# Feed-forward input stage: the four sums of hidden features on GpSimd, and each step's store issued behind the next weight load

**Profile.** The page is one execution under the profiler, slowest core; times in us unless marked ns, Lnnn a source line. Parts: engine busy times, 40 slices in busy tenths (PEclk is TensorE's granted clock), DMA queues, the critical chain, the costliest instruction groups (busy, mean ns, idle before and its releaser), DMA issues. The chain is left out here.

```text
span 2877.7 us, 39729 instructions
## 1 busy us (share of the span) xinstructions
PE 2514.2 (87%) x13948; PEld 2277.2 (79%) x13948; DVE 1902.5 (66%) x3630; ACT 1317.2 (46%) x2480; POOL 318.7 (11%) x346
## 2 busy tenths in 40 slices
PE   4999999994679977898877979589989997999998
PEld 4899989994557766888865858589989996888887
DVE  6689878975768877766634333477787774555464
ACT  4464434533568865464335033344454543333342
POOL 0110000005700002211103223000000000000000
PEclk7999999997789987987989989799999998999999
DMA  3353424337500012421336655455445456446464
GB/s 115 131 167 128 157 100 129 123 108 212 169 18 12 12 63 65 143 105 47 119 133 201 178 188 181 151 160 167 137 136 163 141 154 233 164 156 217 154 227 153
DMA packets 337120, 396.85 MB, mean 138 GB/s; under 512 B 28800, under 2 KB 274432, under 8 KB 331968
## 3 DMA queue, kind: packets, MB, share of 16 engines
q1 hardware_dynamic: 303408, 371.72, 40.3%
q10 hardware_dynamic: 33552, 23.04, 2.5%
HBM read 269.38 MB, written 124.55 MB: 137 GB/s over the span
## 5 line engine op out<-in xcount | busy, mean ns | idle before, releaser
L389 PE MATMUL proj_ps<-x_hi,win_hi 128*128 128x384 f32 x1064 | 362.4, 341 | 37.4 <-DVE win_lo L573 22.8
L2384 PE MATMUL ff_ps<-ffx_hi,w_hi 128*128 128x384 f32 x896 | 308.2, 344 | 66.5 <-DVE ff_both L2537 34.6
L389 PE MATMUL proj_ps<-x_hi,win_lo 128*128 128x384 f32 x1064 | 360.2, 338 | 0.0
L389 PE MATMUL proj_ps<-x_lo,win_hi 128*128 128x384 f32 x1064 | 360.1, 338 | 0.0
L2384 PE MATMUL ff_ps<-ffx_hi,w_lo 128*128 128x384 f32 x896 | 305.3, 341 | 0.0
L2384 PE MATMUL ff_ps<-ffx_lo,w_hi 128*128 128x384 f32 x896 | 305.2, 341 | 0.0
L2745 PE MATMUL y_ps<-w_hi,hid_hi 128*128 128x512 f32 x672 | 262.2, 390 | 21.5 <-DVE w_lo L2822 21.5
L2745 PE MATMUL y_ps<-w_hi,hid_lo 128*128 128x512 f32 x672 | 261.9, 390 | 0.0
L2745 PE MATMUL y_ps<-w_lo,hid_hi 128*128 128x512 f32 x672 | 261.9, 390 | 0.0
L389 PEld LDWEIGHTS proj_ps<-x_hi,win_hi 128*128 128x128 f32 x1064 | 203.2, 191 | 41.7 <-DVE x_lo L577 23.3
L2384 PEld LDWEIGHTS ff_ps<-ffx_hi,w_hi 128*128 128x128 f32 x896 | 172.8, 193 | 76.7 <-DVE w_lo L2455 47.3
(11 more groups left out here) (305 smaller groups left out, 5543.4 us busy)
## 6 DMA issues: line engine op xcount, KB each, us to landing
s_hq_s<-ff_stage SPq DMA_DIRECT2D x32, 1344.0 KB, 7.0
hid_raw<-s_hq_s SPq DMA_DIRECT2D x84, 512.0 KB, 4.2
win_raw<-in_w_in SPq DMA_DIRECT2D x38, 1024.0 KB, 5.4
w_raw<-in_w_ff_in SPq DMA_DIRECT2D x32, 1024.0 KB, 9.8
pack_in<-s_dn_s SPq DMA_DIRECT2D x24, 1024.0 KB, 7.1
w_raw<-in_w_ff_out SPq DMA_DIRECT2D x16, 1024.0 KB, 7.0
w_part<-in_w_ff_out SPq DMA_DIRECT2D x16, 1024.0 KB, 6.9
s_gate_s<-proj_stage SPq DMA_DIRECT2D x32, 384.0 KB, 5.9
```

The source lines that it names most:

```text
L389: mm = pe.matmul(out, w[:, q, k], x[:, q, k], start=k == 0 and first == 0, stop=k == KH - 1 and first == 2)
L2384: mm = pe.matmul(out, w[:, q, k], x[:, q, k], start=fresh and k == 0 and first == 0, stop=k == KH - 1 and first == 2, skip_group_check=not ...
```

**Starting point.**

- time, median of 3 runs: 2884.32 us (2879.23 to 2889.22)
- time of the profiled execution: 2879.48 us
- its span: 2877.7 us
- first and last combination `c22` (L2543) of the 32 steps start at: 1882.2 and 2382.8 us
- last of the four sums (L2506), last step: starts at: 2392.7 us
- weight load (L2335): 1024 KB each, issue to landing, median: 9.8 us
- store (L2355): 1344 KB each, issue to landing, median: 7.0 us
- matmuls between 1900 and 2385 us: 2508
- TensorE busy between 1900 and 2385 us: 448.5 us (220.79 + 27.38 + 200.32)
- granted clock in 1900 to 2140 and in 2170 to 2385 us: 0.98 and 0.98

**Computes.**

```python
def trunk(x, ...):
    ...
    hid = jnp.square(jax.nn.relu(rms_norm(x, ln2_pre_g[l]) @ w_ff_in[l]))
    x = x + rms_norm(hid @ w_ff_out[l], ln2_post_g[l])
```

**Modification.** The function `hidden_sums` goes from VectorE's program into a program of its own on GpSimd, with the same four operations and the same waits; GpSimd does nothing else in this stage. In SP's program, the store of a step moves behind the weight load of the next step: in the turn of step j, SP first waits for the cut weights of step j and loads those of step j + 2, and then waits for the sums of step j - 1 and stores that step. The last step is stored behind the loop.

```diff
@@ -2334,6 +2334,11 @@
                 def load_w(u, f):
                     sp.dma_start(raw[:, u].rearrange("p k f n -> p k (f n)"), io["w_ff_in"].rearrange("(k p) n -> p k n", p=P)[:, :, bass.ds(f * 256, 256)]).then_inc(w_in[u], 16)
 
+                def store(u, j, f, half):
+                    sp.wait_ge(s["h_sum"], j * 4 + 4)
+                    sp.dma_start(io["hq_s"][half][:, :, :, bass.ds(f, 1), :].rearrange("o m p a j -> p (o m) (a j)"),
+                                 stage[:, u, H11:HS4 + 1].rearrange("p o m j -> p (o m) j")).then_inc(stored[u], 16)
+
                 load_w(0, 0)
                 load_x(0, X11)
                 for quad in (X21, X22, X12):
@@ -2350,11 +2355,12 @@
                         sp.wait_ge(s["x_lo"], Q)
                         for quad in range(4):
                             load_x(1, quad)
-                    sp.wait_ge(s["h_sum"], j * 4 + 4)
-                    f = j - NJ * half
-                    sp.dma_start(io["hq_s"][half][:, :, :, bass.ds(f, 1), :].rearrange("o m p a j -> p (o m) (a j)"),
-                                 stage[:, u, H11:HS4 + 1].rearrange("p o m j -> p (o m) j")).then_inc(stored[u], 16)
+                    if known(j, NJ):
+                        store(1 - u, j - 1, NJ - 1, 0)
+                    elif not known(j, 0):
+                        store(1 - u, j - 1, j - 1 - NJ * half, half)
                 steps(sp, step)
+                store(1, 2 * NJ - 1, NJ - 1, 1)
                 for u in range(2):
                     sp.wait_ge(stored[u], 16 * NJ)
 
@@ -2385,6 +2391,20 @@
                                                skip_group_check=not fresh)
                         mm.then_inc(s["product"], 1)
                 steps(pe, step)
+
+            @block.gpsimd
+            def _(pool):
+                def hidden_sums(u, j):
+
+                    pool.wait_ge(s["row1_done"], j + 1)
+                    pool.wait_ge(s["row0_done"], j + 1)
+                    pool.tensor_tensor(stage[:, u, HS1], stage[:, u, H21], stage[:, u, H22], ALU.add).then_inc(s["h_sum"], 1)
+                    pool.tensor_tensor(stage[:, u, HS3], stage[:, u, H11], stage[:, u, H21], ALU.subtract).then_inc(s["h_sum"], 1)
+                    pool.wait_ge(s["h_sum"], j * 4 + 1)
+                    pool.tensor_tensor(stage[:, u, HS2], stage[:, u, HS1], stage[:, u, H11], ALU.subtract).then_inc(s["h_sum"], 1)
+                    pool.wait_ge(s["h_sum"], j * 4 + 3)
+                    pool.tensor_tensor(stage[:, u, HS4], stage[:, u, H12], stage[:, u, HS2], ALU.subtract).then_inc(s["h_sum"], 1)
+                steps(pool, lambda u, j, half: hidden_sums(u, j))
 
             @block.scalar
             def _(act):
@@ -2494,19 +2514,6 @@
                     dve.wait_ge(s["x_lo"], token_count(half, A11))
                     dve.tensor_tensor(xraw[:, X11], xraw[:, X21], xraw[:, T2], ALU.subtract).then_inc(s["t4"], 1)
 
-                def hidden_sums(u, j):
-
-                    dve.wait_ge(s["row1_done"], j + 1)
-                    dve.wait_ge(s["row0_done"], j + 1)
-                    dve.tensor_tensor(stage[:, u, HS1], stage[:, u, H21], stage[:, u, H22], ALU.add).then_inc(s["h_sum"], 1)
-                    dve.tensor_tensor(stage[:, u, HS3], stage[:, u, H11], stage[:, u, H21], ALU.subtract).then_inc(s["h_sum"], 1)
-                    dve.wait_ge(s["h_sum"], j * 4 + 1)
-                    dve.tensor_tensor(stage[:, u, HS2], stage[:, u, HS1], stage[:, u, H11], ALU.subtract).then_inc(s["h_sum"], 1)
-                    dve.wait_ge(s["h_sum"], j * 4 + 3)
-                    dve.tensor_tensor(stage[:, u, HS4], stage[:, u, H12], stage[:, u, HS2], ALU.subtract).then_inc(s["h_sum"], 1)
-
-                def mixed_at(q):
-                    return q == 1
                 weight_sums(0, 0)
                 for q in OPENING:
                     if q == S1:
@@ -2554,8 +2561,6 @@
                                 dve.wait_ge(s["p1_p6_p5"], 1)
                             base = mixed if known(j, 0) else part
                             dve.tensor_tensor(stage[:, u, H21], tiles(base[:]), tiles(late_bank(u, j, BANK_D)), ALU.add).then_inc(s["c12_done"], 1)
-                        if mixed_at(q) and not known(j, 0):
-                            hidden_sums(1 - u, j - 1)
                         if late and q == 5:
                             weight_sums(1 - u, j + 1)
                             for n in range(5):
@@ -2574,7 +2579,6 @@
                         if known(j, NJ - 1) and q == 5:
                             fourth(1)
                 steps(dve, step)
-                hidden_sums(1, 2 * NJ - 1)
     end_phase(nc, c)
```

**Effect.** Faster: a run takes 1.3% less time than it did.

The changed kernel takes 2846.36 us (median of 4 runs, 2841.02 to 2854.63) against 2886.0 us for the kernel before (4 runs): the ratio is 0.9868, 95% interval 0.9838 to 0.9899.

The account below looks back on a forecast made before the run. TensorE was taken to bound the stage, standing still for a late VectorE in nearly every step. From 2884 us, 41 us of waiting go and 2 us behind the last step come: 2845 us, between 2834 and 2861.

Parts of the forecast that it names:

- nearly all of TensorE's wait for `ff_both`, 35 to 43 us, would go: Middle of nearly every step: TensorE's wait for VectorE's `ff_both` should nearly all go, 35 to 43 us.
- VectorE gains 2.3 us a step (no wait for the load) and 2.0 us (no feature sums), and so is early enough: VectorE's steps: no load wait and no feature sums, so it reaches `ff_both` about 4.3 us earlier.
- its second term: VectorE ahead of `ff_both`: the four feature sums taken off it were to bring 2.0 us a step.
- a lateness of 1.4 us: At `ff_both`, in the middle of a step: VectorE ordinarily comes about 1.4 us too late for TensorE.
- The 2.7 us that the prediction also names: At `ff_both`: VectorE's lateness in the one step the prediction showed, 2.7 us.
- the load, going 8 us earlier, would not be waited for: Start of VectorE's step: the weight load leaves some 8 us earlier, so its wait, 2.3 us each, should vanish.
- GpSimd needs 4 to 5 us for the four sums: GpSimd's sums: at most 1.27 us each, four taking 4 to 5 us in place of 2.1.
- the two engines might slow each other so much that the store comes too late: GpSimd beside VectorE: late store makes VectorE wait, 1 us more per step, about 2915 us; chance of slower 0.05.
- a place where some wait stays: Turn of the halves, where VectorE also cuts new tokens: some of TensorE's wait stays, no size given.
- the last step costs 2 to 3 us more behind it: Behind the last step: the change's price, 2 to 3 us, paid once.

**Why the prediction was right, and which of its steps was not.**

The prediction was 2845 us, within 2834 to 2861; measured were 2846.36 us, ratio 0.9868 (0.9838 to 0.9899). That it came within 1.4 us is partly luck: the stage became 37.0 us shorter and its end 1.9 us longer, together 35.1 us, where the medians of this measurement lie 39.6 us apart and those of a repeat 26.2 us (2873.89 and 2847.71).

**The main cause is the order of SP's two transfers alone.** SP (SyncE) issues, in one queue, the weight loads and the stores of the finished steps. Before, each weight load (1024 KB) stood in the queue behind the store of a step (1344 KB) and took 9.8 us to land; the store in turn waited for the feature sums. That closed a ring from weight sums over feature sums, store and load to the next weight sums, with a lap of 15.7 us in one step read from the trace and steps of 15.9 us on average outside the turn of the halves, where TensorE's work of a step is 14.56 us. With the store behind the load, and the sums left on VectorE, the ring is open: steps of 14.6 us, 459.9 us from the first to the last addition `c22` (one per step) in place of 500.6, and 0.9848 of the time before (0.9806 to 0.9890). With GpSimd making the sums and the old order of transfers, the kernel was slower than before: 2888.3 against 2873.89 us, ratio 1.0047 (1.0021 to 1.0073).

**That nearly all of TensorE's wait for `ff_both`, 35 to 43 us, would go: right in what is won, but the wait alone is less.** (`ff_both` is the sum that VectorE has to make before TensorE may start product 5 of a step.) That wait fell from 34.6 to 7.4 us, by 27.2 us, or, by what TensorE's weight loads waited for VectorE's low parts of weights, from 47.3 to 14.5 us, by 32.8 us. The stage became 37.0 us shorter: 27.2 us of TensorE's idle time, and 9.8 us by which the same 2573 matmuls were busy for less time. The granted clock of the stage went from 0.98 to 0.99, both close to the upper of its two levels, which in 500 us is up to 5 of these 9.8 us; what the rest is, no run shows.

**That VectorE gains 2.3 us a step (no wait for the load) and 2.0 us (no feature sums), and so is early enough: early enough it was, but this step failed in its second term.** The sum of 4.3 us was set against a lateness of 1.4 us, so that either term alone seemed to be enough; but the sums' 2.0 us were worth nothing. With the sums on GpSimd and the old order of transfers the stage took 10.1 us more than before: 3.9 us in the ordinary steps, where GpSimd's slower sums stand in the same ring, and 6.2 us at the turn of the halves. In the whole change they bring nothing in ordinary steps: `ff_both` ends 1.5 us before TensorE comes to the product that needs it, and with the sums left on VectorE 1.4 us before. More cannot be had, because `ff_both` reads product 3, which ends only 2.1 us before product 5 begins, and takes 0.55 us itself; so on a lateness of 1.4 us VectorE could come at most 2.9 us earlier, not 4.3. What VectorE is spared goes, besides, into the three low parts of weights ahead of `ff_both`: beside GpSimd they take 3.8 us in place of 2.1. The lateness of 1.4 us was a symptom of the ring: steps of 15.9 us less 14.56. (The 2.7 us that the prediction also names are from a step at the turn of the halves, where an operation of 1.75 us on the tokens stood ahead of `ff_both`.)

**That the load, going 8 us earlier, would not be waited for: the outcome is right, the reason is not.** A kernel whose load left as late as before (5.8 us after the weight sums began; before, 6.45), but ahead of the store, had no wait for it either, and took 0.9861 of the time before (0.9802 to 0.9919). The load then landed in 6.5 us, and the store, which nobody waits for, in 9.9. The page "DMA: Bandwidth & Descriptors" of the Trainium skill says in its section "Queues, rings and completion order" that each DMA engine takes the descriptors of a ring in their order; the 9.8 us behind the store against 5.5 us ahead of it agree.

**That GpSimd needs 4 to 5 us for the four sums: too little.** It was reckoned from a sum of 512 elements that had run for 1.27 us; the four take 5.7 us in an ordinary step (1942.12 to 1947.86 in the trace after), 1.46 us for most of them, because VectorE works at the same time. Alone, in the last step, one takes 0.99 us.

**That the two engines might slow each other so much that the store comes too late: the slowing came, its harm did not come by that way.** In ordinary steps the store still left 7.8 us behind the load, and nothing waited for its buffer. What it cost lay at the turn of the halves, where VectorE also cuts the tokens of the second half, and which the prediction had named only as a place where some wait stays. There VectorE has no room: five steps took 88.2 us with the whole change, 84.5 us with the sums on VectorE, 76.3 us with the whole change and sums of an eighth of the size, and 87.2 us before. So the whole change gains nothing there: to be rid of the sums would be worth 8.2 us (84.5 - 76.3) if GpSimd hardly slowed VectorE, and the slowing takes more than that back. Outside the turn the stage took 500.6 - 87.2 = 413.4 us before and 463.6 - 88.2 = 375.4 us after: 38.0 us, all of the gain.

**That the last step costs 2 to 3 us more behind it: right.** It costs 1.9 us (19.6 against 17.7 us from the last `c22` to the next stage's first load).

Left open: how much of the difference between the whole change and the store's place alone is real. The traces show 4.9 us, the medians 16 us, and the intervals of the ratios (0.9866 to 0.9929, and 0.9806 to 0.9890) overlap.

**What to carry to other kernels.**

Where an engine waits for a load in every step, follow the ring back: what the load waited for, and what stood ahead of it in its queue. If a lap is longer than the busiest engine's work of a step (here 15.7 against 14.56 us), the lap sets the step, and work that is moved to a slower engine inside the same ring gains nothing (here steps of 16.1 us on average in place of 15.9). Issue the transfer that an engine waits for ahead of the one that nobody waits for: here the swap of two adjacent transfers, at the same point in the step, brought the whole gain of the ordinary steps.

**What the runs showed of the hardware.**

- VectorE and GpSimd slowed each other when both read two tensors in SBUF: a sum of 128x384 on GpSimd went from 0.99 to 1.46 us, and a difference of 128x512 on VectorE from 0.69 to 1.50 us, the two alternating about every 1.43 us (a VectorE operation ends 0.55 us behind a sum, the next sum 0.88 us behind that). VectorE's `ff_part`, with one operand in PSUM, took its usual 0.54 us in the same stretch. The page "SBUF — State Buffer" of the Trainium skill, section "SBUF: two separate sides", describes an exclusive lock on a shared pair of ports between a GpSimd operation and a VectorE operation with two inputs in SBUF; the alternation, and the spared operation with a PSUM operand, agree.
- A load of 1024 KB landed in 5.5 us with the store of 1344 KB issued 5.5 us behind it, in 6.5 us with the store issued 0.6 us behind it, and in 9.8 us when issued 0.4 to 1 us behind the store. The store took 6.2 us issued well behind the load, and 9.9 us right behind it.
